# Value products of 64 keys in pairs of two heads, in an encoder block with dilated attention

**Profiler page.** One profiled execution on the slowest core, in us unless ns is written; L12 is line 12 of the kernel. 1 busy time (PEld: TensorE's weight loads), 2 busy tenths in 40 slices (PEclk: granted clock), 3 DMA queues, 4 the chain that ended last, 5 costly groups with the idle time before them and its releaser, 6 DMA issues.

```text
span 1482.9 us, 23797 instructions; the slowest of 8 cores (1466.2 to 1482.9 us)
## 1 busy us (share of the span) xinstructions
PE 1359.3 (92%) x7880; PEld 670.9 (45%) x7880; DVE 788.8 (53%) x1183; ACT 600.9 (41%) x825; POOL 299.4 (20%) x236
## 2 busy tenths in 40 slices
PE   0959999999998998799899998979999999999995
PEld 0324444444554454355455554434444444444442
DVE  1434555454554564455455567666656666574533
ACT  2225555554553342233233342234444444544454
POOL 0100211111021322000000003343332424142320
PEclk9969999999999999899999999999999999999998
DMA  9834766765587757868853528756564737363531
GB/s 212 196 92 100 194 175 175 196 175 138 107 168 148 150 108 129 124 119 137 163 124 82 110 63 220 160 146 175 177 183 137 198 122 213 128 185 119 175 103 80
DMA packets 162502, 219.01 MB, mean 148 GB/s; under 512 B 50974, under 2 KB 99623, under 8 KB 161232
## 3 DMA queue, kind: packets, MB, share of 16 engines
q1 hardware_dynamic: 121312, 141.99, 35.0%
q0 software_dynamic: 28896, 41.68, 19.2%
q10 hardware_dynamic: 12176, 33.82, 7.1%
HBM read 208.19 MB, written 50.94 MB: 175 GB/s over the span
## 4 chain that ended last, share of the span: by engine, by line
PE 70%; DMA 13%; DVE 6%; issue 3%; SPq 3%; ACT 2%; POOL 0%; ACTq 0%; DVEq 0%; POOLq 0%
PE p_pj L836 10%; PE p_pj L844 7%; DMA o_scr<-s_odb 6%; PE p_st L996 6%; PE p_od L975 5%; PE p_pj L855 4%; PE p_st L836 4%; PE p_pj L852 3%; PE p_st L1007 3%; PE p_st L951 3%; PE p_pj L996 3%; PE p_st L1018 3%; PE p_od L996 3%; PE p_st L920 2%; DMA s_masks<-pd_scr 2%
## 5 line engine op out<-in xcount | busy, mean ns | idle before, releaser
L1148 ACT ACTIVATE s_psb<-p_st 128x1024 bf16<-128x1024 f32 x192 | 183.1, 987 | 294.6 <-PE p_st L951 173.7
L836 PE MATMUL p_pj<-s_ws,s_xnb 128*128 128x512 bf16 x720 | 170.4, 383 | 0.0
L844 PE MATMUL p_pj<-s_xnb,s_ws 128*128 128x320 bf16 (+3 forms) x1008 | 166.5, 315 | 0.0
L1384 DVE COPY s_odb<-p_od 128x1024 f32<-128x1024 f32 x96 | 117.2, 1220 | 39.8 <-DMA o_scr<-s_odb 35.6
L1612 POOL TENSOR_TENSOR s_o<-s_o,s_o 128x512 f32<-128x512 f32 x60 | 93.5, 1559 | 209.5 <-DMA s_o<-o_scr 204.9
L1375 DVE TENSOR_TENSOR s_pmb<-s_psb,s_masks 128x1024 bf16<-128x1024 bf16 x128 | 89.5, 699 | 85.5 <-ACT s_psb L1148 60.2
L1602 POOL TENSOR_TENSOR s_merged<-s_mg 128x512 bf16<-128x512 f32 x64 | 87.5, 1367 | 228.5 <-DVE s_mg L1427 228.5
L1570 POOL TENSOR_SCALAR s_ws<-s_stg,s_gain 128x512 bf16<-128x512 f32 x48 | 75.8, 1589 | 264.1 <-DMA s_stg<-w_in 264.1
L844 PEld LDWEIGHTS p_pj<-s_xnb,s_ws 128*128 128x128 bf16 x1008 | 92.4, 98 | 71.5 <-issue 1.6
L975 PE MATMUL p_od<-s_pmb,s_va 128*128 128x256 bf16 (+2 forms) x960 | 103.5, 250 | 13.6 <-DVE s_odb L1384 10.3
L1281 DVE TENSOR_TENSOR s_kb<-p_pj,s_rb 128x320 bf16<-128x320 f32 (+3 forms) x126 | 65.2, 528 | 74.8 <-PE p_pj L844 74.5
(11 more groups left out here) (195 smaller groups left out, 2041.5 us busy)
## 6 DMA issues: line engine op xcount, KB each, us to landing
o_scr<-s_odb SPq DMA_DIRECT2D x192, 128.0 KB, 3.8
s_o<-o_scr SPq DMA_DIRECT2D x90, 256.0 KB, 5.4
s_rowb<-x ACTq DMA_DIRECT2D x39, 512.0 KB, 10.4
s_xt<-x_nat SPq DMA_DIRECT2D x32, 512.0 KB, 6.5
s_xnb<-x_res POOLq DMA_DIRECT2D x12, 1280.0 KB, 14.3
s_xres<-x SPq DMA_DIRECT2D x28, 512.0 KB, 5.0
out<-s_xres SPq DMA_DIRECT2D x28, 512.0 KB, 3.1
s_stg<-w_in ACTq DMA_DIRECT2D x12, 1024.0 KB, 12.6
```

Source lines behind the costliest of these rows:

```text
L836: ins = PE.matmul(out, lhsT=xtokens(S, t, dc), rhs=w[:, 2, dc, :] if kind == "v" else wai[:, dc, :], start=(dc == 0), stop=(dc == 7))
L844: ins = PE.matmul(out[:, 0:n], lhsT=w[:, 0, dc, 128 * p:128 * p + 128], rhs=x[:, dc, c0:c0 + n], start=(dc == 0), stop=(dc == 7))
L1148: ACT.activation(out=psb[n % 2][:, :, 0:m], in_=st_of(u, half)[:, :, 0:m], func=AF.Exp, scale=0.125).then_inc(sem("exp"), 1)
L1384: DVE.tensor_copy(out=odb[u % 2][:, :, :], in_=od[:, :, :]).then_inc(sem("od"), 1)
```

**Timings so far.**

- median of 3 runs: 1491.81 us (1484.99 to 1504.38)
- profiled execution, span of its slowest core: 1482.9 us (all cores: 1466.2 to 1482.9)
- PE busy, matmuls: 1359.3 us (92%), 7880
- PE weight loads busy: 670.9 us (45%), 7880
- DVE, ACT, POOL busy: 788.8 us, 600.9 us, 299.4 us
- value products (line 975), busy: 103.5 us, 960 matmuls
- granted TensorE clock, mean: 0.971 to 0.979 on the 8 cores
- chain of waits: PE 70%, DMA 13%, DVE 6%
- PE busy from 560 to 700 us: 125.9 us of 140
- PE busy from 700 to 850 us: 143.9 us of 150

**Reference program.**

```python
h = rmsnorm(x, norm_gain)                       # (4, 8192, 1024)
z = h @ w_in                                    # (.., 8192)
a_in, a_gate, q, k, v, b_gp, g_logits = split(z)
y_a = (multiscale_pool(a_in, w_pool) * silu(a_gate)) @ w_proj_a
# q, k, v: 3 groups x 8 heads of 64; (window, dilation) = (128, 1), (512, 4), (2048, 16):
# each query sees 64 keys on either side and itself, in steps of the dilation
for g, (window, dil) in enumerate(DILATED_GROUPS):
    offs = arange(-64, 65) * dil
    s = q[g] . k[g][pos + offs] / 8 + rel_bias(offs)
    outs[g], lses[g] = softmax(s) @ v[g][pos + offs], logsumexp(s)
att = sum(softmax(lses over g) * outs)
y_b = (att * silu(b_gp)) @ w_proj_b
gates = sigmoid(g_logits + b_gate)
x = x + (gates[0] * y_a + gates[1] * y_b) @ w_out
return rmsnorm(x, final_gain)
```

**Patch.** Each value product took 128 keys and all the queries that any of them reaches. Now it takes 64 keys and the 192 queries (or fewer at the edges) that these reach, on one half of the array's rows. Two of them form a pair: the lower 64 keys of a tile on the rows 0 to 63 and the upper 64 keys on the rows 64 to 127, at first for two different heads ("straight"), later with the heads exchanged ("crossed"), so that both heads get both halves. The two of a pair write different banks. The crossed products are issued after the scores and wait for the last straight product by a semaphore of their own. From step 8 on, the straight products of the unit before now stand ahead of the scores, where all value products stood behind them. A unit has 20 value products instead of 10.

```diff
+def row_pairs(S, half):
+    if group_of(S) == 2:
+        r = 32 * half
+        if half == 0:
+            return (((1, 128, 0, 192), (0, 0, 192, 192)), ((0, 0, 192, 128), (1, 256, 64, 128)),
+                    ((2, 384, 384, 64), (2, 416, 448, 64)))
+        return ((4, 128 + r, 0, 192), (3, r, 192, 192)), ((3, r, 192, 128), (4, 256 + r, 64, 128))
+    if half == 0:
+        return (((4, 384, 0, 128), (0, 0, 128, 128)), ((0, 0, 128, 64), (4, 448, 64, 64)),
+                ((1, 0, 256, 192), (1, 64, 320, 192)))
+    return ((2, 128, 0, 192), (2, 192, 64, 192)), ((3, 256, 256, 192), (3, 320, 320, 192))
...
-        def values(u, half):
+        def products(u, half, swap):
             S, p = u // 4, u % 4
+            for i, pair in enumerate(row_pairs(S, half)):
+                for side, (t, out0, col, n) in enumerate(pair):
+                    j, rows = side ^ swap, slice(64 * side, 64 * side + 64)
+                    out, pm = od[:, j, :], pmb[half][rows, j, col:col + n]
+                    if group_of(S) < 2:
+                        out = out[:, out0:out0 + n]
+                    else:
+                        out = bass.AP(out.tensor, out.offset + out0, [list(out.ap[0]), [64, n // 32], [1, 32]])
+                        pm = pm.rearrange("p (c q) -> p c q", q=32)
+                    ins = PE.matmul(out, lhsT=va[rows, vslot(S, t), p, 64 * j:64 * j + 128],
+                                    rhs=pm, start=(half == swap == i == 0), stop=False, skip_group_check=True)
+            return ins
+
+        def straight(u, half):
+            S = u // 4
             pe.wait_ge(*K.at["mk", u, half])
             if half == 0:
                 if u:
                     pe.wait_ge(*K.at["od", u - 1])
                 pe.wait_ge("ones", 12)
-            k = half
-            for i, (t, q0, m, col) in enumerate(stage(S, half)):
+            elif S < LEAD:
+                pe.wait_ge(*K.at["pv", u, 0])
+            for t, _, _, _ in stage(S, half):
                 if not (t == 0 and group_of(S) < 2 and not begins(S)):
                     pe.wait_ge(*K.at["e", "v", S, t])
-                for j in range(2):
...
-            filled(ins, ("pv", u, half))
+            products(u, half, 0).then_inc(sem("pa"), 1)
+
+        def crossed(u, half):
+            pe.wait_ge(*K.at["pa", u, half if u // 4 < LEAD else 1])
+            filled(products(u, half, 1), ("pv", u, half))
...
                 if S < LEAD:
                     if u:
-                        values(u - 1, 1)
+                        straight(u - 1, 1)
                     scores(u, 0)
+                    if u:
+                        crossed(u - 1, 1)
                     for key in first_groups(S + 1, p):
                         project(key)
-                    values(u, 0)
+                    straight(u, 0)
                     scores(u, 1)
+                    crossed(u, 0)
                     for key in second_groups(S + 1, p):
                         project(key)
                 else:
+                    if u > 4 * LEAD:
+                        straight(u - 1, 0)
+                    straight(u - 1, 1)
                     scores(u, 0)
                     scores(u, 1)
                     if u > 4 * LEAD:
-                        values(u - 1, 0)
-                    if u:
-                        values(u - 1, 1)
+                        crossed(u - 1, 0)
+                    crossed(u - 1, 1)
                     for key in first_groups(S + 1, p) + second_groups(S + 1, p):
                         project(key)
         for half in range(2):
-            values(4 * NSTEP - 1, half)
+            straight(4 * NSTEP - 1, half)
+        for half in range(2):
+            crossed(4 * NSTEP - 1, half)
```

More of the change, by code:

```diff
@@ L275, in values @@
     def values(self, u, half):
+        self.mark(("pa", u, half), "pa")
         self.mark(("pv", u, half), "pv")
```

**Effect.** Change in run time: -1.3%.

| | before | changed |
|---|---|---|
| median | 1492.36 us (11 runs) | 1478.62 us (11 runs) |
| ratio of the runs, 95% interval | | 0.9871 [0.9821, 0.9920] |
| profiled execution, its slowest core | 1482.9 us | 1477.6 us |
| matmuls of PE, busy | 7880, 1359.3 us | 8840, 1351.8 us |

The ratio leaves out runs in which one die had a lower clock, four of the changed kernel's among them (1510 to 1668 us), which the medians hold. In a second set, on one chip and with fewer runs, the changed kernel took 1471.45 us against 1491.69 us, ratio 0.9883 [0.9754, 1.0012], an interval that still includes no change. The change gains about 1.3%, with 0.8% as the lower edge of the better measured interval.

What follows compares the result with a forecast made beforehand. The prediction took TensorE to bound the attention steps; 32 x 0.12 + 32 x 0.07 + 32 x 0.06 = 8 us, less idle-stretch and exponential-delay losses, left about 6 us gained: 1486 us, between 1472 and 1502 us.

Steps and rivals of the forecast that it cites:

- TensorE sets the time of these stages, so that what its stream saves mostly counts: Attention steps: TensorE busy 92% of the span, so a shorter stream mostly counts, except between 560 and 700 us.
- Accumulating pairs overlap as the scores do: Value products: the two of a pair stream together, so 3072 columns per unit take 1536 column times, 0.64 us.
- The way to the slower side: Accumulating pairs don't overlap: 0.43 us more per unit, 40 us in all, about 1530 us; slower by over 2% given 7%.
- The gain of a unit from step 8 on: Value products per unit: 0.12 us less in steps 8 to 15, about 0.07 us less in steps 16 to 23.
- The turns between full and half height stay as many from step 8 on: Around scores and value products: the number of turns between heights, taken as 0.1 us, does not change.
- The first eight steps gain half of 0.06 us per half of a unit: Steps 0 to 7: 0.06 us saved per half, half taken back because crossed products wait behind only 0.2 us of scores.
- Straight products ahead of the scores delay what follows: Attention steps: straight products ahead of the scores delay the exponentials, part of the deduction from 8 to about 6 us.

**Why the forecast of a small gain was right, and its size too small.**

The main cause of the gain is the columns that TensorE no longer streams in steps 8 to 23. With the changed kernel's pairs, order and waits kept and only the full query ranges put back, the kernel took 1491.49 us, 1.0018 of the kernel before on the same chip, where the change itself stands at 0.9871. Call block the stretch from the start of the last projection matmul ahead of a unit's scores and value products to the first projection matmul behind them. The block of a unit gained 1.746 - 1.522 = 0.224 us in steps 8 to 15 and 1.586 - 1.416 = 0.170 us in steps 16 to 23, and 32 x 0.224 + 32 x 0.170 = 12.6 us. Steps 8 to 23 as a whole became 12.8 and 7.6 us shorter in two pairs of traces, 10.2 us in the mean, and the stretch from the first scores of all to the last value product 14.0 and 9.5 us, 11.8 us in the mean.

Point by point:

- **TensorE sets the time of these stages, so that what its stream saves mostly counts: right, with a part lost to waits.** Blocks shorter by 12.6 us made steps 8 to 23 shorter by 10.2 us, and blocks longer by 21 us in the kernel with the straight products moved behind the scores made them 12 us longer. It is not one for one in each stage: steps 16 to 23 gained 3.1 and 2.2 us, although their blocks gained 5.4 us, because TensorE now idles there for 9.6 and 9.4 us instead of 6.7 and 6.0 us. Steps 8 to 15 gained 9.7 and 5.4 us for 7.2 us of blocks; idle time moves these too, 16.4 and 12.7 us before and 14.2 and 13.9 us after. Below, the waits of PE in steps 16 to 23 on core 3, first of the kernel before and then of the changed one; the wait for the copy `s_odb` of `p_od` was on that core's list in neither trace of the kernel before.

```profile
PE p_pj L852 <- DVE s_kb L1281: 5.6, 2, 3.9
```

```profile
PE p_pj L869 <- DVE s_kb L1316: 4.3, 2, 3.3
PE p_od L983 <- DVE s_odb L1419: 2.5, 2, 1.4
```

- **Accumulating pairs overlap as the scores do: right.** Accumulating pairs are two value products on the two halves of the array's rows that add into two banks. Five pairs of straight products stream 768 column times, 0.32 us, and took 0.343 us. The way to the slower side, all columns of the half-height products one after another and about 1530 us, did not come.
- **The gain of a unit from step 8 on, forecast as 0.12 and 0.07 us: the step that failed.** The products were priced as 0.64 us of columns, plus 0.01 us for each of the ten pairs, plus 0.03 us for two pairs of 64 columns. This made 0.77 us for the ten pairs of a unit in steps 8 to 15; the ten pairs took about 2 x 0.343 = 0.69 us, the turn back to full height not counted. A pair costs 0.023 / 5 = 0.005 us over its columns on average, and the short pair nothing that shows: in the first eight steps three pairs of 128, 64 and 192 columns and two of 192, both 384 columns, took 0.178 and 0.176 us. The long products before cost 0.036 us over their columns themselves (0.889 us for 2048). So old and new products carry about the same overhead, 0.04 and 0.05 us, where the forecast had 0.13 us for the new ones, and the difference of the columns at the full clock, 512 / 2400 = 0.213 us and 384 / 2400 = 0.160 us, would have been the better forecast; what was measured is 0.01 us above either.
- **The turns between full and half height stay as many from step 8 on: right.** There were two at a unit's block before and there are two now, each about 0.1 us: the last projection matmul ahead of the block takes 0.312 us to the next start in both kernels, where it takes 0.216 us without a turn, and the turn back moved from the scores (0.545 us, now 0.439) to the crossed products (0.428 us against 0.343 for the straight ones). The Trainium skill, in TensorEngine Tiling (Array Packing), Key Properties, says that changing the tiling mode drains TensorE. The traces agree, with 0.1 us a turn.
- **The first eight steps gain half of 0.06 us per half of a unit: too much.** They gained nothing in the blocks: 1.084 us against 1.078 in the longer half, 0.975 against 0.971 in the other. The 0.107 us of columns saved went back into the wait of the crossed products for the straight ones: the scores between them stream 0.213 us, and the crossed products started 0.318 us after them, 0.105 us late. The turns were two per half and stayed two. With the old products put back in these steps alone, the kernel took 1475.81 us, 0.9929 of the kernel before, and the steps 313.3 us, against 312.8 and 311.7 us in the changed kernel and 314.0 and 313.6 us before. That these steps became about 1.5 us shorter, close to the 1.9 us forecast for them, is not explained by their blocks; a fit here would be luck.
- **The time: 1486 us forecast, 1478.62 us measured, inside 1472 to 1502 us and within 2%.** That range holds the time of the kernel before as well, so that landing in it says little about the steps of the forecast. The forecast gain was about 6 us, the measured one 14 us by the medians and 19 us by the ratio, with an interval from 12 to 27 us. The blocks account for 12.6 us, near the lower edge of that interval. What the rest is was not settled: the first scores started 6.8 us and, in the second pair, 2.7 us earlier in the changed kernel, though no instruction ahead of them differs. Most of this lies in one wait of TensorE, for the DMA of the mask tables: 9.4, 7.8 and 8.1 us (means of the cores) in the three traces of kernels with products of 128 keys throughout, and 3.0 to 7.3 us in the five with products of 64 keys. Cores of the kernel before alone start their first scores anywhere from 75.3 to 90.2 us, which speaks for chance in when the tables land; that all five traces with products of 64 keys lie below the other three speaks against it.
- **Straight products ahead of the scores delay what follows: right in kind.** In the kernel before, with its value products moved ahead of the scores and nothing else changed, the time rose to 1.0081 of before. In the changed kernel this order is still the better one, because it covers a stall: with the straight products behind the scores, directly ahead of the crossed ones, each unit stalled 0.31 us and the kernel took 1483.26 us, 0.9996 of before, so the gain was gone.

**What to carry to other kernels.**

Where a band leaves a block of 128 keys by 256 queries partly empty, two products of 64 keys by 192 queries for two heads side by side in the array save what the columns say, a quarter here in steps 8 to 15, and pairs cost hardly more than their columns down to 64. The exchange of the halves into the same two banks, with a semaphore between them, brings a stall of some 0.3 us between the last straight and the first crossed product. Put other work of half height there: 0.43 us of scores covered it, and 0.21 us of scores left 0.1 us of it, as much as the half of a unit had saved. Grouping all half-height work together keeps the turns, 0.1 us each, at two per block.

**What was not expected of the hardware.**

- A pair of half-height products that accumulate into two banks costs 0.005 us over its columns (0.343 us for five pairs that stream 0.320 us), and a pair with 64 columns no more than that.
- A wait of TensorE for its own last instruction is long. With nothing in between, the last straight pair streams 0.08 us, and the first crossed product was held back for 0.31 us more. In the first eight steps 0.397 us lay between the starts of the two: 0.262 us until the semaphore rose and 0.135 us from there to the crossed product.
- The busy time of a line can rise (103.5 to 108.6 us) while what it costs the engine falls by 12.6 us; the full columns in pairs showed 127.8 us of busy time, and from step 8 on blocks as long as before.
